# Hybrid decoder layer on 8 cores: how the transfers of x are laid out in memory and in the ring

**Trace summary.** One profiled execution on the slowest core, in us unless ns is written; L12 is line 12 of the kernel. 1 busy time (PEld: TensorE's weight loads), 2 busy tenths in 40 slices (PEclk: granted clock), 3 DMA queues, 4 the chain that ended last, 5 costly groups with the idle time before them and its releaser, 6 DMA issues.

```text
span 666.0 us, 11574 instructions; the slowest of 8 cores (660.4 to 666.0 us)
## 1 busy us (share of the span) xinstructions
PE 531.5 (80%) x3698; PEld 268.8 (40%) x3752; DVE 477.2 (72%) x811; ACT 310.7 (47%) x694; POOL 53.2 (8%) x94
## 2 busy tenths in 40 slices
PE   1111101579999999999999999999998999999992
PEld 1111101234544447644455554544443444444441
DVE  1000000059999989999999899999999658948886
ACT  1111111118312158652999997999959216102211
POOL 2211113001000000000000000000021000000000
PEclk9999999969999989999999999999998999999998
DMA  8999999998944584334525987357549982171523
GB/s 137 178 183 183 181 185 186 183 252 211 164 81 89 79 147 93 65 61 77 111 49 95 155 155 128 64 93 117 110 65 155 161 287 93 64 252 64 197 120 126
DMA packets 19195, 89.84 MB, mean 135 GB/s; under 512 B 2208, under 2 KB 2368, under 8 KB 12352
## 3 DMA queue, kind: packets, MB, share of 16 engines
q0 software_dynamic: 13440, 75.54, 60.3%
q1 hardware_dynamic: 5696, 13.57, 6.1%
HBM read 139.06 MB, written 8.79 MB: 222 GB/s over the span
## 4 chain that ended last, share of the span: by engine, by line
PE 59%; DMA 21%; issue 8%; ACT 5%; DVE 5%; DVEq 0%; SPq 0%; POOL 0%; ACTq 0%; POOLq 0%
PE psf L749 35%; PE psf L934 17%; DMA wb<-wada 13%; DMA wres<-wslabs 4%; DVE vT L1265 3%; DMA wb<-wslabs 2%; PE psf L800 2%; DMA oht<-onehot 2%; PE psf L866 1%; PE psf L906 1%; ACT P L1058 1%; PE psf L854 1%; ACT Pb L1068 1%; ACT L1058 1%; PE psf L878 1%
## 5 line engine op out<-in xcount | busy, mean ns | idle before, releaser
L749 PE MATMUL psf<-hT,wb 128*128 128x512 bf16 (+1 forms) x1309 | 259.3, 351 | 5.0 <-ACT sgcT L1011 1.2
L1265 DVE SCALAR_TENSOR_TENSOR vT<-uT,cpk,vT 128x512 f32<-128x512 f32 x300 | 206.6, 745 | 3.1 <-ACT vT L1033 1.0
L749 PEld LDWEIGHTS psf<-hT,wb 128*128 128x128 bf16 x1344 | 115.0, 98 | 132.9 <-issue 6.8
L749 PE MATMUL psf<-chl,wb 128*128 128x2 bf16 x768 | 23.4, 164 | 96.3 <-DMA wb<-wada 96.3
L1170 DVE COPY mtmp<-psf 128x2 f32<-128x2 f32 x16 | 2.6, 160 | 118.8 <-PE psf L749 118.8
L969 ACT ACTIVATE hT<-xst,modT,s1T 128x544 bf16<-128x544 f32 (+1 forms) x32 | 26.3, 861 | 107.7 <-DVE s1T L1175 63.7
L749 PEld LDWEIGHTS psf<-chl,wb 128*128 128x128 bf16 x768 | 22.2, 101 | 100.3 <-issue 99.1
L934 PE MATMUL psf<-woutb,yTa 128*128 128x512 bf16 x251 | 60.5, 379 | 0.6 <-DVE sgcT L1326 0.3
L934 PE MATMUL psf<-woutb,sgcT 128*128 128x512 bf16 x251 | 60.7, 379 | 0.3
L1058 ACT ACTIVATE P<-psf,nm 128x161 f32<-128x161 f32 x128 | 48.6, 395 | 4.8 <-DVE nm L1273 4.2
L1068 ACT ACTIVATE Pb<-P,rden 128x160 bf16<-128x160 f32 x128 | 44.1, 421 | 1.1 <-PE psf L866 1.0
(11 more groups left out here) (147 smaller groups left out, 641.4 us busy)
## 6 DMA issues: line engine op xcount, KB each, us to landing
wb<-wada POOLq DMA_DIRECT2D x24, 1024.0 KB, 19.3
wb<-wslabs POOLq DMA_DIRECT2D x19, 1024.0 KB, 11.6
woutb<-wout POOLq DMA_DIRECT2D x16, 512.0 KB, 15.8
vT<-xs SPq DMA_DIRECT2D x7, 1024.0 KB, 11.1
out<-vT POOLq DMA_DIRECT2D x6, 1024.0 KB, 4.7
xst<-xT POOLq DMA_DIRECT2D x8, 608.0 KB, 35.9
xst<-xT POOLq DMA_DIRECT2D x8, 544.0 KB, 21.6
wres<-wslabs POOLq DMA_DIRECT2D x2, 1024.0 KB, 31.1
```

Source lines behind the costliest of these rows:

```text
L749: ins = e.matmul(out, lhsT=l, rhs=r, start=(i == 0), stop=(i == len(pairs) - 1))
L1265: e.scalar_tensor_tensor(out=acc[:, lo:lo + n], in0=ub[:, 2 + j + lo:2 + j + lo + n], scalar=cpk[:, C_CW + r * 31 + j:C_CW + r * 31 + j + ...
```

**Timings so far.**

| | before |
|---|---|
| median of 3 runs | 668.95 us (667.33 to 669.69) |
| profiled execution, its own time | 667.56 us |
| span of its slowest core (core 6) | 666.0 us |
| PE busy | 531.5 us (80%) |
| DVE busy | 477.2 us (72%) |
| ACT busy | 310.7 us (47%) |
| DMA queue q0 | 13440 packets, 75.54 MB, 60.3% of 16 engines |
| x transfers of 544 tokens | 8, 544 KB each, median 21.6 us from issue to landing |
| x transfers of 608 tokens | 8, 608 KB each, median 35.9 us |

**Task.**

```python
c_act = jax.nn.silu(c)
mod = (c_act @ w_ada[l] + b_ada[l])[:, None, :]
shift, scale, gate = jnp.split(mod, 3, axis=-1)
h = x * (1.0 + scale) + shift                 # x (1, 8192, 2048) float32
proj = h @ w_in[l]
q, k, v, g_attn, glu_a, glu_b, g_conv = jnp.split(proj, SPLIT_POINTS, axis=-1)
y_attn = banded_sink_attention(q, k, v, rel_bias, sinks[l]) * jax.nn.silu(g_attn)
y_conv = conformer_conv(glu_a, glu_b, ...) * jax.nn.silu(g_conv)
y = jnp.concatenate([y_attn, y_conv], axis=-1) @ w_out[l]
x = layer_norm(ALPHA * x + gate * y, ln_g[l], ln_b[l])
```

**Change tried.** On the host, x is stored as 16 contiguous blocks, `xa` for the 544-token transfers and `xb` for the 608-token ones; in a block each partition's two channel blocks follow each other. In the ring buffer the second channel block now begins at `w` rather than at the fixed pitch of 608. Number, order, queue and bytes of the transfers are the same, and so are ScalarE's operations but for the offset they read from.

```diff
-    xT_d = dram("xT", [128, KC, TT])
+    xa_d = dram("xa", [8, 128, 2 * 544])
+    xb_d = dram("xb", [8, 128, 2 * XW])
...
             def x_load(n):
-                tg, p = n // 8, n % 8
-                lo, w = (col(-32), 544) if tg == 0 else (col(512), XW)
+                x_d, w = (xa_d, 544) if n < 8 else (xb_d, XW)
                 if n >= NXS:
                     e.wait_ge(s_h, 2 * (n - NXS) + 2)
                     e.wait_ge(d_x[n % NXS], 16 * (n // NXS))
-                e.dma_start(out=xst[n % NXS][:, :, 0:w], in_=xT_d.ap()[:, 2 * p:2 * p + 2, lo:lo + w]
-                            ).then_inc(d_x[n % NXS], 16)
+                e.dma_start(out=A(xst[n % NXS], 0, [[1, 2 * w]]), in_=x_d.ap()[n % 8, :, :]).then_inc(d_x[n % NXS], 16)
...
-                e.activation(out=hT[:, kc, lo:lo + w], in_=xst[n % NXS][:, kc % 2, 0:w], func=AF.Identity,
+                e.activation(out=hT[:, kc, lo:lo + w], in_=A(xst[n % NXS], (kc % 2) * w, [[1, w]]), func=AF.Identity,
                              bias=modT[:, kc:kc + 1], scale=s1T[:, kc:kc + 1]).then_inc(s_h, 1)
...
+        xa = np.ascontiguousarray(xT[:, :, 608:].reshape(128, 8, 2 * 544).transpose(1, 0, 2))
+        xb = np.ascontiguousarray(xT[:, :, :XW].reshape(128, 8, 2 * XW).transpose(1, 0, 2))
```

More of the change, by code:

```diff
@@ L1522, in make_in_maps @@
         m = dict(shared)
-        m.update(xT=xT, xs=np.ascontiguousarray(x2[s0:s0 + T]), cpack=cpi)
+        xa = np.ascontiguousarray(xT[:, :, 608:].reshape(128, 8, 2 * 544).transpose(1, 0, 2))
+        xb = np.ascontiguousarray(xT[:, :, :XW].reshape(128, 8, 2 * XW).transpose(1, 0, 2))
+        m.update(xa=xa, xb=xb, xs=np.ascontiguousarray(x2[s0:s0 + T]), cpack=cpi)
         maps.append(m)
```

**Effect.** The edit hardly moved the run time (-0.39%).

| | before | after |
|---|---|---|
| median of 6 runs | 668.73 us | 666.26 us |
| profiled execution, its own time | 667.56 us | 665.58 us |
| span of its slowest core | 666.0 us (core 6) | 664.0 us (core 1) |
| median span of the cores of die 0, of die 1 | 664.9, 664.3 us | 660.2, 659.6 us |

The ratio after to before is 0.9961 (95% interval 0.9946 to 0.9975): 2.6 us faster. In the profiled executions the typical core gained more (4.7 us) than the slowest (2.0 us).

The account below looks back on a forecast made before the run. Until 140 us the kernel was taken as bound by its transfers; half of a possible 5.2 us saving on x's eight 544-token transfers gave 668.95 - 2.6, about 666.4 us, with 8 chances in 10 for 662.8 to 669.6 us.

Parts of the forecast that it names:

- Until 140 us the kernel is bound by its transfers: Before TensorE runs on the second resident slab: DMA engines have no gap, share 1.01; the rest moves forward as a block.
- the rate may rise towards that of the stores: x's 544-token reads: from 283 GB/s towards the output stores' 423 at full share; fully 10.5 us, 5.2 us saved.
- The eight transfers cost 15.7 us of all 16 engines, of which 2.6 go: 544-token transfers ahead of the second resident slab: 4.46 MB at 283 GB/s; engine time given back starts the projections earlier.
- The strongest way to the other side: Reads of x: one contiguous block is slower from shared memory, 10% on 15.7 us, 670.5 us; slower by over 0.3%: 0.09.
- Nothing from the 608-token transfers: They lie behind the slab, under TensorE work that already starts at 140.6 us and goes on; given no gain.
- half of a difference between loads and stores: Reads of x: stores run the other way with 8 KB per partition, so half of 5.2 us was taken, 2.6 us.

**Why the time came out as forecast, and the mechanism did not.**

The cause of the outcome, outright: the old tensor of x was read as two runs of 2176 bytes per partition with the 128 partitions 73,728 bytes apart (18 times 4096), and the two together delayed the weights behind the 544-token transfers. Three kernels that kept both, with only the 608-token transfers compact, stayed within 0.16% of before (ratios 0.9984, 0.9989, 0.9993; they differ in the ring's gap and in where a run begins). Taking either one away brought all of the change's 0.9961:

- Pitch changed, two runs kept: with 2304 unused bytes after each row the partitions were 76,032 bytes apart, and the ratio was 0.9960 (one chip, five runs).
- One run of 4352 bytes, pitch of 73,728 kept, for all transfers of x: 0.9946 (0.9930 to 0.9962).
- Two runs of 2176 bytes in a compact block: 0.9935 without a gap in the ring, 0.9957 with it.

So neither the pitch alone nor the second run alone cost measurable time. The change took away both. Its other half, the ring without a gap, did nothing: with the old ring pitch put back the ratio was 0.9958.

Point by point:

- **Until 140 us the kernel is bound by its transfers, and what is won there moves everything behind it.** Right. The start of TensorE on the second resident slab came 3.0 us earlier (140.04 to 137.02 us, mean of eight cores), and the rest of the span stayed at 524.1 and 523.2 us. The slowest core sets the time, and 2.6 us of it arrived.
- **"With one run of 4352 bytes per partition in place of two of 2176, the rate may rise towards that of the stores."** This is the step that failed. The rate hardly rose: queue q0, which carries x and the weights, read 323 GB/s before and 324 after. Nor is the run's length a price by itself: a compact block with two runs of 2176 bytes took 209 ns per packet (one packet is one partition's two channel blocks), as the change's 207, and reached a ratio of 0.9935. Fewer runs helped only at the old pitch, where two took 264 to 272 ns, wherever they began and whatever the ring pitch, and one took 238. The time does not follow the packet either: kernels at 238 and 228 ns had as much of the gain as those at 207.
- **The eight transfers cost 15.7 us of all 16 engines, of which 2.6 go.** Their packets' recorded time, summed and divided by 16, was 17.4 us and became 13.2: 4.2 us less. But the weight packets beside them became longer, from 782 to 809 ns, which over the 19 weight transfers of the stage is 4.0 us more (118.9 to 123.0). On another chip, the changed kernel against one with the 544-token transfers' old layout in memory had 3.8 us less for x and 3.1 us more for weights. So engine time given back by x did not start the projections earlier as such; the packets beside it took most of it.
- **What did shorten the wait.** The read rate of queue q0, which carries weights and x, hardly moved from its first packet, at 3.5 us, to the start on the second resident slab of `w_in`, 323 to 324 GB/s, worth 0.5 us. By the start before, q0 had read 44.10 MB, after, 43.31 MB, of which 42.2 MB were needed; 0.79 MB at 324 GB/s is 2.4 us. Together that is 2.9 of the 3.0 us. This is an account and not a cause: at one rate, an earlier start and a smaller excess (what was read beyond the needed 42.2 MB) are the same fact. What it shows is that the gain lay mostly in the order in which bytes arrived, and little in the rate. A likely reading, not shown: the 16 engines share each transfer, some lagged the others more before, and the others went on with later transfers. The trace does not name the engine of a packet. In all eleven traces the excess went with the layout: 1.77 to 2.07 MB in the four with two runs at the pitch of 73,728 bytes, 0.77 to 1.11 MB in the seven others.
- **The strongest way to the other side: a compact block might be read more slowly.** The opposite held.
- **Nothing from the 608-token transfers.** Nearly so. With them alone changed the ratio was 0.9984 (0.9973 to 0.9995), about 1 us; two other variants that also had them changed and kept the old pitch for the rest gave 0.9989 and 0.9993, with intervals that reach 1.

That 2.6 us came out as forecast is thus partly luck: half of a difference between loads and stores was taken as a rise in rate, and the rate rose by 0.4%.

What stays open: why two runs at this pitch are slow, and which other pitches are. The Trainium skill, DMA: Bandwidth & Descriptors, section "Latency and other measured facts", reports that row pitches at large powers of two (from 512 KiB up) lower the rate of copies between tensors in HBM, infers that the streams fall on the same memory channels, and restores the rate with a pad of 4 KiB. The runs here agree in part, at a much smaller pitch that is no power of two: 2304 bytes of pad took the packets from between 264 and 266 ns, on two other chips, down to 228. But the queue's read rate hardly moved, and with one run per partition the pitch cost no time. Channels as such are in no trace.

**What to carry to other kernels.**

When a stream of strided reads bounds a stage, look at the number of runs and the pitch between partitions together: here it took both to cost time, and undoing either won all of it. A pad is the cheapest trial: 2304 unused bytes per row were worth as much here as a repack of the 544-token part. Where the engines are already full, do not price a change by the busy time of the packets it touches, since the others may take up what is freed; look at how much of the later transfers has been moved when the awaited one lands. The excess over what it needed is the wait that can be won at an unchanged rate.

**What the runs showed of the hardware that was not expected.**

- Two runs of 2176 bytes cost no more than one of 4352 when the partitions lay close together: 209 and 207 ns. At the pitch of 73,728 bytes one run took 238 ns and two took 264 to 272; at 76,032 two took 228.
- The median packet of 4352 bytes took 168 ns on core 0 both before and after. Only the tail changed: on the mean of the cores 27% of them took over 250 ns before, 11% after.
- Running x at 207 in place of 272 ns per packet left the read rate of the queue at 323 to 324 GB/s per core with all eight reading. The Trainium skill, HBM Reference, section "Specifications (TRN2)", gives a core whose neighbour also reads an effective share of about 358 GB/s; 323 to 331 GB/s in these traces are 90 to 92% of it, which fits a stream that memory limits, though no run here took the neighbours away.
- A second piece per partition costs GpSimd 0.18 us per issue (535 to 717 ns) and the kernel nothing. It is the same whether the pieces lie in memory or are made by a gap in the ring alone: one run read into the old ring pitch took 717 ns too.
